# Three value buffers, gates copied by GpSimd, and the low halves of two weight blocks on VectorE, in the first stage of a hybrid decoder step

## The chip, the cores and the metric

One Trainium2 chip, eight cores. Every core runs the same program and branches to its own share of the tokens; the cores exchange nothing. The metric is the device time of the slowest core in microseconds, the median of three runs.

## What is computed

One layer of a decoder, for a prompt of 2048 tokens and eight samples of eight tokens each. Only the first lines of the layer matter here:

```python
a = rms_norm(x, g_mix_pre)
z = a @ w_in
qk_pre, v_m, o_m, gates, q_a, k_a, v_a = jnp.split(z, cuts, axis=-1)
...
h_a = dilated_attention_prompt(q_a, k_a, v_a, slopes)   # 6 heads x 64
h_m, C, n, m = mlstm_chunkwise(...)                     # 5 heads x 128, uses gates
```

`v_a`, `k_a` and `q_a` have 384 columns each, `gates` 10. An mLSTM, an output projection and a SwiGLU feed-forward part follow, each with its norm.

## The kernel before, in words

The kernel has four stages with a barrier between them: `stage_projections` (the one that is changed), `stage_attention`, `stage_mlstm`, `stage_mix_and_ffn`. Each core holds its own tokens and all those before them that its attention needs, as far as 2048 back. Core 7 has 160 own tokens, 1888 before them and 8 sample tokens: 17 tiles of up to 128 tokens, of which 11 are far (their values are needed by stride only), 4 near and 2 own.

Every float32 matrix product is made of three bf16 products of high and low halves (`three`, lines 248 to 252). So x and each block of weights is split: ScalarE writes the high half (a copy to bf16, line 230 for weights, 393 for x), another engine the low half (the difference, line 238 for weights, 457 for x). Weights come in two pieces a block through two raw buffers; the next piece may be loaded once `w_split` says that the low half of the one before is made (line 213).

The value loop, one step for each tile t, is written out by hand on every engine:
- SyncE loads the tile twice, features down (line 320, three buffers) and tokens down (line 326, two), and in step NT/2 the key weights.
- VectorE in step t: gain times x (452), the diagonal matrix of 1/rms for tile t − 3 (466), gates and values of tile t − 4 out of PSUM times 1/rms (479, 480), the low half of x (457), the low half of the values of tile t − 5 (486).
- ScalarE in step t: high half of x (393), squares of the token rows (398), the values' high half for tile t − 4 (415), the row of 1/rms for tile t − 7 (404); in two steps a piece of the key weights (437).
- TensorE in step t: 24 matmuls of 394 columns for values and gates (L250 to L252, `ps_v`, three banks), then the product that spreads 1/rms of tile t − 4 into a row (363, two banks). Value tile t waits for the rescaled values of tile t − 3.
- GpSimd in step t: mean square and power −0.5 for tile t (543, 545), the store of the far values of tile t − 5 to DRAM (551) or of own values to the output (554); in steps NT/2 + 3 and + 4 the low half of a piece of the key weights (566).

The rescaled values stand in two buffers `v_f`, their bf16 halves of far tiles in two buffers `v_far`; ScalarE waits at line 411 until the store of two tiles before has left the buffer. Then come the units: for each chunk of up to 512 tokens and each pair of heads 24 matmuls for keys, and at the end for queries (365 to 377); VectorE rescales (503, 501), ScalarE and VectorE make the halves (422, 514). GpSimd loads the far values back ordered by class (571), makes the low halves of the query weights (574) and stores the keys. `q_cls` holds the queries' halves, padded with zeros, which GpSimd writes at the start (558).

The lines that say who waits for whom around the values:

```python
pe.wait_ge(vf_done, t - 2)                                   # 347, TensorE, t >= 3
act.wait_ge(far_out[t % 2], 16 * (t // 2))                   # 411, ScalarE, t >= 2
pe.wait_ge(row_kept, t - 1)                                  # 362, TensorE, t >= 2
dve.wait_ge(rstd_done, t + 1)                                # 461, 471, VectorE
k.split_low(pool, Weights.K_A, [t - NT // 2 - 3], nc.gpsimd) # 566, GpSimd
```

Of the kernel before, what the change touches and what calls it, by code (L numbers as in the profile page):

```python
# [7 lines left out]
BF16 = mybir.dt.bfloat16  # L8
# [246 lines left out]
def stage_projections(k):  # L255


    nc, sh, d = k.nc, k.sh, k.d
    NT, XR, XT, DIAGS = sh.n_tiles, 3, 2, 4
    with ExitStack() as ctx:  # L260
        sb = lambda n, s, t=F32: ctx.enter_context(nc.sbuf_tensor(f"{sh.name}_{n}", s, t))
        pb = lambda n: ctx.enter_context(nc.psum_tensor(f"{sh.name}_{n}", [P, BANK], F32))
# [16 lines left out]

        x_in, tok_in = [k.early.x_first_in] + k.sems(*(f"p_x_in{i}" for i in range(1, XR))), k.sems(*(f"p_tok_in{i}" for i in range(XT)))  # L280
        (ident_in, power_set, ones_set, gates_set, scaled, x_high, x_low, squared, ms_done, rstd_done, diag_done, row_ready, row_kept, v_ready, vf_done,
         v_high, v_low, unit_ready, kf_done, k_high, k_low, q_zero) = k.sems(
            "p_ident_in", "p_power_set", "p_ones_set", "p_gates_set", "p_scaled", "p_x_high", "p_x_low", "p_squared", "p_ms_done", "p_rstd_done", "p_diag_done",
            "p_row_ready", "p_row_kept", "p_v_ready", "p_vf_done", "p_v_high", "p_v_low", "p_unit_ready", "p_kf_done", "p_k_high", "p_k_low",
            "p_q_zero")
        v_out, far_out, k_out = k.sems("p_v_out0", "p_v_out1"), k.sems("p_far_out0", "p_far_out1"), k.sems("p_k_out0", "p_k_out1")
        (class_in, new_in) = k.sems("p_class_in", "p_new_in")


# [21 lines left out]
        with nc.Block() as block:  # L311
# [76 lines left out]
            @block.scalar  # L388
            def _(act):
                def high(t):  # L390
                    s, n = sh.tiles[t]
                    act.wait_ge(scaled, t + 1)
                    nc.scalar.activation(k.x_hi[:, :, s:s + n], x_raw[t % XR][:, :, 0:n], ACT.Copy).then_inc(x_high, 1)

                def square(t):
                    n = sh.tiles[t][1]
                    act.wait_ge(tok_in[t % XT], 16 * (t // XT + 1))
                    nc.scalar.activation(x_tok[t % XT][0:n, :], x_tok[t % XT][0:n, :], ACT.Square,
                                         accum_out=sumsq[0:n, t:t + 1]).then_inc(squared, 1)

                def keep_row(t):
                    s, n = sh.tiles[t]
                    act.wait_ge(row_ready, t + 1)
                    nc.scalar.activation(k.rstd_row[:, s:s + n], ps_r[t % 2][:, 0:n], ACT.Copy).then_inc(row_kept, 1)

                def value_high(t):
                    n = sh.tiles[t][1]
                    act.wait_ge(vf_done, t + 1)
                    if t < sh.far_tiles:
                        if t >= 2:  # L410
                            act.wait_ge(far_out[t % 2], 16 * (t // 2))
# [3 lines left out]
                    nc.scalar.activation(to, v_f[t % 2][0:n, :], ACT.Copy).then_inc(v_high, 1)  # L415

                def unit_high(u):
                    act.wait_ge(kf_done, u + 1)
                    if u == k_units:
                        act.wait_ge(q_zero, 1)  # L420
                    for of, hi, lo in parts(u):
                        ins = nc.scalar.activation(hi, of, ACT.Copy)
                    ins.then_inc(k_high, 1)

                high(0)
                k.split_high(act, Weights.V_A)
                for t in range(NT + 7):
                    if 0 < t < NT:
                        high(t)
                    if t < NT:  # L430
                        square(t)
                    if 4 <= t < NT + 4:
                        value_high(t - 4)
                    if 7 <= t:
                        keep_row(t - 7)
                    if t in (NT // 2 + 2, NT // 2 + 3):
                        k.split_high(act, Weights.K_A, None, [t - NT // 2 - 2])
                for u in range(len(units)):
                    if u == 2:
                        k.split_high(act, Weights.Q_A, (v_ready, NT))  # L440
                    unit_high(u)

            @block.vector
            def _(dve):
# [23 lines left out]
                def value(t):  # L468
                    n = sh.tiles[t][1]
                    dve.wait_ge(v_ready, t + 1)  # L470
                    dve.wait_ge(rstd_done, t + 1)
                    if t >= 2:
                        dve.wait_ge(v_low, t - 1)
                    if t >= 2 and t - 2 >= sh.pre_tiles:
                        dve.wait_ge(v_out[t % 2], 16 * len([o for o in own_tiles if o <= t - 2 and o % 2 == t % 2]))
                    if t == 0:
                        nc.vector.memset(k.gates[:, :, :], 0.0).then_inc(gates_set, 1)
                        dve.wait_ge(gates_set, 1)
                    nc.vector.tensor_scalar(k.gates[0:n, t, :], ps_v[t % 3][0:n, D_A:D_A + N_GATES], k.rstd_tok[0:n, t:t + 1], None, ALU.mult)
                    nc.vector.tensor_scalar(v_f[t % 2][0:n, :], ps_v[t % 3][0:n, 0:D_A], k.rstd_tok[0:n, t:t + 1], None, ALU.mult).then_inc(vf_done, 1)  # L480

                def value_low(t):
                    n = sh.tiles[t][1]
                    dve.wait_ge(v_high, t + 1)
                    to = v_far[t % 2][0:n, :, :] if t < sh.far_tiles else k.v_near[0:n, t - sh.far_tiles, :, :]
                    nc.vector.tensor_tensor(to[:, 1, :], v_f[t % 2][0:n, :], to[:, 0, :], ALU.subtract).then_inc(v_low, 1)

                def unit(u):
                    j, c, p = units[u]
# [31 lines left out]
                for t in range(1, NT + 5):  # L521
                    if t < NT:
                        scale(t)
                    if 3 <= t < NT + 3:
                        diagonal(t - 3)
                    if 4 <= t < NT + 4:
                        value(t - 4)
                    if t < NT:
                        low(t)
                    if 5 <= t:  # L530
                        value_low(t - 5)
                for u in range(len(units)):
                    unit(u)
                    if u >= 1:
                        unit_low(u - 1)
                unit_low(len(units) - 1)

            @block.gpsimd
            def _(pool):
# [7 lines left out]
                def store_values(t):  # L547
                    s, n = sh.tiles[t]
                    if t < sh.far_tiles:
                        pool.wait_ge(v_low, t + 1)  # L550
                        pool.dma_start(v_dram[s:s + n, :], v_far[t % 2][0:n, :, :].rearrange("p i c -> p (i c)")).then_inc(far_out[t % 2], 16)
                    elif t >= sh.pre_tiles:
                        pool.wait_ge(vf_done, t + 1)
                        pool.dma_start(d["v_new"][s - sh.pre:s - sh.pre + n, :], v_f[t % 2][0:n, :]).then_inc(v_out[t % 2], 16)
# [12 lines left out]

                for i in range(2):
                    pool.wait_ge(far_out[i], 16 * len(range(i, sh.far_tiles, 2)))
                    pool.wait_ge(v_out[i], 16 * len([o for o in own_tiles if o % 2 == i]))  # L570
# [1762 lines left out]
```

## Time and profile before

| | us |
|---|---|
| runs | 761.43, 761.57, 764.33, median 761.57 |
| the profiled execution | 763.7 |
| its span on the slowest core, core 7 | 761.9 |
| TensorE busy in it | 668.8 (88%) |
| VectorE busy | 430.4 (56%) |
| ScalarE busy | 294.1 (39%) |
| GpSimd busy | 156.8 (21%) |

The profile is of one execution; times in it count from the first instruction of the core. TensorE appears as PE, its weight loads as PEld, VectorE as DVE, ScalarE as ACT, GpSimd as POOL, the queue of SyncE as SPq. PEclk is the granted clock of TensorE, 1.00 being 2.4 GHz and 0.50 being 1.2 GHz. In a list of instructions the columns are start, duration, engine, line, operation, result and operands, shape, and in brackets the idle time ahead of it with what ended it. Matmuls overlap, so their durations exceed their spacing.

### The profile page before, as it was taken

To read this page: it belongs to the slowest core of one execution; us is meant where nothing else is said; L and a number is where in the kernel's file an instruction comes from. 1 tells how busy PE (TensorE), PEld (TensorE's weight loads), DVE (VectorE), ACT (ScalarE), POOL (GpSimd) and SP (SyncE) were. 2 spreads that over 40 slices of the span, in tenths; PEclk is the share of its full clock that TensorE was granted. 3 is DMA by queue.
4 is the path that set the end of the run, shared out by engine and by line. 5 is a ranking of instruction groups with operands and counts; after the bars stand their busy time and mean duration, and the time that the engine had idled before them with its cause. 6 is when DMAs were issued, how large, how long until landed. Compare 5 with 4: busy or idle time off the path is not lost. (4 is left out here: it accounts for less than half of the span.)

```text
span 761.9 us, 13978 instructions; the slowest of 8 cores (705.9 to 761.9 us)
## 1 busy us (share of the span) xinstructions
PE 668.8 (88%) x5732; PEld 484.8 (64%) x5732; DVE 430.4 (56%) x850; ACT 294.1 (39%) x540; POOL 156.8 (21%) x197
## 2 busy tenths in 40 slices
PE   0489798999798889999999989999996869999894
PEld 0245464457587755676896556565654759999894
DVE  0587862333536553302424677777884458999762
ACT  0555641322343512201213333443444546667550
POOL 0243631300021200000000211212324353333211
PEclk9999998999757889979999999999995779999997
DMA  5599745200314242000203100202112736888931
GB/s 126 181 293 316 222 131 126 83 1 15 104 45 135 91 128 83 1 1 1 70 2 114 59 29 29 66 11 84 35 60 63 273 104 193 277 272 309 307 140 37
DMA packets 27475, 87.95 MB, mean 115 GB/s; under 512 B 5773, under 2 KB 9174, under 8 KB 27168
## 3 DMA queue, kind: packets, MB, share of 16 engines
q1 hardware_dynamic: 26054, 81.46, 33.4%
q0 software_dynamic: 1328, 5.32, 2.3%
q8 instruction: 51, 0.84, 0.5%
q14 instruction: 42, 0.34, 0.3%
HBM read 82.75 MB, written 4.01 MB: 114 GB/s over the span
## 5 line engine op out<-in xcount | busy, mean ns | idle before, releaser
L238 DVE TENSOR_TENSOR share_f_w_cut<-share_f_w_raw,share_f_w_cut 128x1024 bf16<-128x1024 f32 (+1 forms) x60 | 89.7, 1533 | 14.0 <-ACT share_f_w_cut L230 14.0
L250 PE MATMUL share_m_ps_u<-share_w_cut,share_x_hi 128*128 128x384 bf16 (+7 forms) x304 | 92.4, 304 | 2.9 <-PEq L196 2.7
L252 PE MATMUL share_m_ps_u<-share_w_cut,share_x_lo 128*128 128x384 bf16 (+7 forms) x304 | 92.2, 303 | 0.0
L251 PE MATMUL share_m_ps_u<-share_w_cut,share_x_hi 128*128 128x384 bf16 (+7 forms) x304 | 92.2, 303 | 0.0
L250 PE MATMUL share_f_ps<-share_f_h_in,share_f_w_cut 128*128 128x168 bf16 x352 | 79.0, 241 | 7.0 <-DVE share_f_h_in L2005 3.8
L251 PE MATMUL share_f_ps<-share_f_h_in,share_f_w_cut 128*128 128x168 bf16 x352 | 79.0, 241 | 0.0
L252 PE MATMUL share_f_ps<-share_f_h_in,share_f_w_cut 128*128 128x168 bf16 x352 | 78.9, 241 | 0.0
L250 PE MATMUL share_p_ps_v<-share_w_cut,share_x_hi 128*128 128x394 bf16 (+2 forms) x136 | 46.9, 345 | 36.2 <-DVE share_w_cut L238 29.2
L238 POOL TENSOR_TENSOR share_w_cut<-w_raw,share_w_cut 128x1536 bf16<-128x1536 f32 (+1 forms) x20 | 52.9, 2649 | 119.2 <-ACT share_w_cut L230 119.1
L250 PE MATMUL share_m_ps_u<-share_x_hi,share_w_cut 128*128 128x512 bf16 (+3 forms) x240 | 75.9, 321 | 0.7 <-ACT share_m_o_gate L1175 0.7
L252 PE MATMUL share_m_ps_u<-share_x_hi,share_w_cut 128*128 128x512 bf16 (+3 forms) x240 | 75.8, 321 | 0.0
L251 PE MATMUL share_m_ps_u<-share_x_lo,share_w_cut 128*128 128x512 bf16 (+3 forms) x240 | 75.8, 321 | 0.0
L230 ACT ACTIVATE share_f_w_cut<-share_f_w_raw 128x1024 bf16<-128x1024 f32 (+1 forms) x60 | 65.2, 1131 | 4.9 <-PE share_f_ps L252 4.1
L1490 DVE SCALAR_TENSOR_TENSOR hare_m_cache_then_chunks<-hare_m_cache_then_chunks,share_m_taps 128x512 f32<-128x512 f32 (+2 forms) x90 | 57.3, 637 | 8.1 <-ACT hare_m_cache_then_chunks L1217 5.8
L1411 DVE TENSOR_TENSOR share_m_gates_then_own<-share_m_ps_u,share_m_w_r 128x384 f32<-128x384 f32 (+3 forms) x30 | 14.7, 490 | 76.4 <-PE share_m_ps_u L252 76.3
L1198 ACT ACTIVATE share_m_vw<-share_m_gates_then_own 128x384 bf16<-128x384 f32 (+3 forms) x30 | 14.1, 472 | 93.5 <-DVE share_m_gates_then_own L1411 93.5
L251 PE MATMUL share_p_ps_v<-share_w_cut,share_x_hi 128*128 128x394 bf16 (+2 forms) x136 | 46.7, 343 | 0.0
L252 PE MATMUL share_p_ps_v<-share_w_cut,share_x_lo 128*128 128x394 bf16 (+2 forms) x136 | 46.6, 342 | 0.0
L250 PE MATMUL share_p_ps_k<-share_x_hi,share_w_cut 128*128 128x512 bf16 (+2 forms) x144 | 46.2, 327 | 0.0
L251 PE MATMUL share_p_ps_k<-share_x_lo,share_w_cut 128*128 128x512 bf16 (+2 forms) x144 | 46.2, 327 | 0.0
L252 PE MATMUL share_p_ps_k<-share_x_hi,share_w_cut 128*128 128x512 bf16 (+2 forms) x144 | 46.0, 326 | 0.0
L250 PEld LDWEIGHTS share_p_ps_v<-share_w_cut,share_x_hi 128*128 128x128 bf16 (+2 forms) x136 | 14.0, 103 | 46.6 <-issue 38.7
(320 smaller groups left out, 1678.8 us busy)
## 6 DMA issues: line engine op xcount, KB each, us to landing
share_f_w_raw<-in_weights SPq DMA_DIRECT2D x44, 512.0 KB, 5.1
share_f_w_raw<-in_weights SPq DMA_DIRECT2D x16, 704.0 KB, 6.3
share_p_x_tok_then_unit<-in_share_x_rows SPq DMA_DIRECT2D x15, 512.0 KB, 6.0
w_raw<-in_weights SPq DMA_DIRECT2D x10, 768.0 KB, 4.5
w_raw<-in_weights SPq DMA_DIRECT2D x14, 512.0 KB, 3.6
share_a_bias_then_probs<-in_share_bias SPq DMA_DIRECT2D x12, 379.0 KB, 3.0
share_p_x_raw<-in_share_x_turned SPq DMA_DIRECT2D x5, 512.0 KB, 6.9
x_first<-in_share_x_turned SPq DMA_DIRECT2D x5, 512.0 KB, 6.2
```

The costliest lines, as they stand in the source:

```text
L230: self.nc.scalar.activation(self.cut_of(j)[:, 0, half * n:half * n + n], buf[:, 0:n], ACT.Copy).then_inc(self.w_high, 1)
L238: (engine or self.nc.vector).tensor_tensor(cut[:, 1, half * n:half * n + n], self.raw(p)[0][:, 0:n], cut[:, 0, half * n:half * n + n], ALU ...
L250: pe.matmul(out, w_hi, x_hi, start=first, stop=False, skip_group_check=True)
L251: pe.matmul(out, w_hi, x_lo, start=False, stop=False, skip_group_check=True)
L252: return pe.matmul(out, w_lo, x_hi, start=False, stop=last, skip_group_check=True)
L1198: nc.scalar.activation(vw[0:n, 0, t, h0:h1, 0:HD_M], of, ACT.Copy).then_inc(v_high, 1)
L1411: nc.vector.tensor_tensor(to, of, w_r[0:n, t, h0:h1].unsqueeze(2).to_broadcast([n, h1 - h0, P]), ALU.mult).then_inc(vf_done, 1)
L1490: nc.vector.scalar_tensor_tensor(y[g % YS][:, 0:n], z[g % 2][:, i:i + n], taps[:, c, i:i + 1], y[g % YS][:, 0:n], ALU.mult, ALU.add).then_ ...
```

## The change

- `v_f` and the buffers for far values become three (`VR`). Two of the three `v_far` lie in the area of `q_cls`, whose zeroing moves to just before the far values are loaded back.
- Values and gates leave PSUM in one VectorE instruction of 394 columns; GpSimd copies the 10 gate columns to `gates` (`keep_gates`) and zeroes `gates` at the start instead of VectorE. VectorE waits for the copy of three tiles before.
- The low halves of the key weights are made by VectorE in the same two steps; those of the query weights by VectorE behind units 3 and 4.

```diff
-        v_f = [sb(f"p_v_f{i}", [P, D_A]) for i in range(2)]
-        v_far = [sb(f"p_v_far{i}", [P, 2, D_A], BF16) for i in range(2)]
+        v_f = [sb(f"p_v_f{i}", [P, D_A + N_GATES]) for i in range(VR)]
+        q_area = k.q_cls[:, :, :, :, :].rearrange("p i q a n -> p (i q a n)")
+        v_far = [q_area[:, i * 2 * D_A:(i + 1) * 2 * D_A].rearrange("p (i c) -> p i c", i=2) for i in range(2)] + [sb("p_v_far2", [P, 2, D_A], BF16)]
...
@@ scalar @@
-                        if t >= 2:
-                            act.wait_ge(far_out[t % 2], 16 * (t // 2))
-                        to = v_far[t % 2][0:n, 0, :]
+                        if t >= VR:
+                            act.wait_ge(far_out[t % VR], 16 * (t // VR))
+                        to = v_far[t % VR][0:n, 0, :]
...
@@ vector @@
-                    if t >= 2:
-                        dve.wait_ge(v_low, t - 1)
...
-                    if t == 0:
-                        nc.vector.memset(k.gates[:, :, :], 0.0).then_inc(gates_set, 1)
-                        dve.wait_ge(gates_set, 1)
-                    nc.vector.tensor_scalar(k.gates[0:n, t, :], ps_v[t % 3][0:n, D_A:D_A + N_GATES], k.rstd_tok[0:n, t:t + 1], None, ALU.mult)
-                    nc.vector.tensor_scalar(v_f[t % 2][0:n, :], ps_v[t % 3][0:n, 0:D_A], k.rstd_tok[0:n, t:t + 1], None, ALU.mult).then_inc(vf_done, 1)
+                    if t >= VR:
+                        dve.wait_ge(v_low, t - VR + 1)
+                        dve.wait_ge(gates_kept, t - VR + 1)
...
+                    nc.vector.tensor_scalar(v_f[t % VR][0:n, :], ps_v[t % 3][0:n, 0:D_A + N_GATES], k.rstd_tok[0:n, t:t + 1], None, ALU.mult).then_inc(vf_done, 1)
...
                     if 5 <= t:
                         value_low(t - 5)
+                    if t in (NT // 2 + 3, NT // 2 + 4):
+                        k.split_low(dve, Weights.K_A, [t - NT // 2 - 3])
                 for u in range(len(units)):
                     unit(u)
                     if u >= 1:
                         unit_low(u - 1)
+                    if u in (3, 4):
+                        k.split_low(dve, Weights.Q_A, [u - 3])
...
@@ gpsimd @@
+                def keep_gates(t):
+                    n = sh.tiles[t][1]
+                    pool.wait_ge(vf_done, t + 1)
+                    nc.gpsimd.tensor_copy(k.gates[0:n, t, :], v_f[t % VR][0:n, D_A:D_A + N_GATES]).then_inc(gates_kept, 1)
+
+                nc.gpsimd.memset(k.gates[:, :, :], 0.0).then_inc(gates_set, 1)
...
-                nc.gpsimd.memset(k.q_cls[:, :, :, :, :], 0.0).then_inc(q_zero, 1)
...
                     if t < NT:
                         inverse_rms(t)
+                    if 4 <= t < NT + 4:
+                        keep_gates(t - 4)
                     if t >= 5:
                         store_values(t - 5)
-                    if t in (NT // 2 + 3, NT // 2 + 4):
-                        k.split_low(pool, Weights.K_A, [t - NT // 2 - 3], nc.gpsimd)
...
+                nc.gpsimd.memset(k.q_cls[:, :, :, :, :], 0.0).then_inc(q_zero, 1)
                 pool.dma_start(k.v_class[0:sh.far_keys, :, :, :].rearrange("j r i c -> j r (i c)"),
                                v_dram.rearrange("(j r) c -> j r c", r=CLASSES)).then_inc(class_in, 16)
                 pool.dma_start(k.v_new[0:DEC_SEQ, :], d["v_new"][sh.own:sh.mine, :]).then_inc(new_in, 16)
-                k.split_low(pool, Weights.Q_A, engine=nc.gpsimd)
```

## Rows read from the trace of the kernel before

**Rows 1.** the cores: span and mean granted TensorE clock
```profile
core 4: 753.5 us, clock 0.944
...
core 7: 761.9 us, clock 0.922
```
**Rows 2.** who waited for whom, TensorE, 23 to 190 us, core 7
```profile
PE share_p_ps_v L250 <- DVE share_p_v_f L480: 7.0, 3, 4.2
PE share_p_ps_r L363 <- ACT share_rstd_row L404: 4.4, 4, 1.6
```
**Rows 3.** TensorE's instructions behind waits, in order of time, core 7
```profile
45.00 0.33 PE L250 MATMUL share_p_ps_v<-share_w_cut,share_x_hi 128*128 128x394 bf16 x1 [2.23 <-DVE share_p_v_f L480]
...
68.80 0.46 PE L363 MATMUL share_p_ps_r<-share_p_diag,share_p_ones 128*128 128x128 f32 x2 [1.25 <-ACT share_rstd_row L404]
...
87.03 0.49 PE L250 MATMUL share_p_ps_v<-share_w_cut,share_x_hi 128*128 128x394 bf16 x1 [4.24 <-DVE share_p_v_f L480]
...
116.93 0.46 PE L363 MATMUL share_p_ps_r<-share_p_diag,share_p_ones 128*128 128x128 f32 x2 [1.65 <-ACT share_rstd_row L404]
...
118.27 1.13 PE L363 MATMUL share_p_ps_r<-share_p_diag,share_p_ones 128*128 128x128 f32 x3 [0.88 <-ACT share_rstd_row L404]
```
**Rows 4.** stretches of 5 us, core 7: PE, PEld, DVE, ACT, POOL, PEclk, DMA, GB/s
```profile
45.00:50.00 5.00, 5.00 (x20) 2.51 (x21) 4.58 (x7) 3.37 (x7) 0.74 (x2) 0.66 0.91 301
...
65.00:70.00 5.00, 3.75 (x24) 2.13 (x22) 2.87 (x7) 2.03 (x4) 1.42 (x3) 1.00 1.04 337
...
85.00:90.00 5.00, 2.98 (x10) 1.41 (x11) 5.00 (x7) 1.30 (x5) 3.06 (x5) 0.66 0.65 210
...
120.00:125.00 5.00, 5.00 (x15) 1.86 (x14) 0.00 (x0) 0.00 (x0) 1.05 (x2) 0.58 0.82 197
```
**Rows 5.** VectorE's instructions, core 7
```profile
27.22 3.51 DVE L238 TENSOR_TENSOR share_w_cut<-w_raw,share_w_cut 128x1576 bf16<-128x1576 f32 x2 [0.18 <-ACT share_w_cut L230]
...
43.87 0.20 DVE L477 MEMSET share_gates<- 128x170 f32 x1
...
44.25 0.61 DVE L480 TENSOR_SCALAR share_p_v_f<-share_p_ps_v,share_rstd_tok 128x384 f32<-128x384 f32 x1
...
83.05 3.17 DVE L466 TENSOR_SCALAR share_p_diag<-share_ident,share_rstd_tok 128x128 f32<-128x128 f32 x1
...
89.54 3.12 DVE L466 TENSOR_SCALAR share_p_diag<-share_ident,share_rstd_tok 96x96 f32<-96x96 f32 x1
...
95.98 0.27 DVE L466 TENSOR_SCALAR share_p_diag<-share_ident,share_rstd_tok 128x128 f32<-128x128 f32 x1
...
99.93 0.27 DVE L466 TENSOR_SCALAR share_p_diag<-share_ident,share_rstd_tok 128x128 f32<-128x128 f32 x1
...
142.75 0.69 DVE L503 TENSOR_TENSOR share_p_x_tok_then_unit<-share_p_ps_k,share_rstd_row 128x512 f32<-128x512 f32 x1 [3.19 <-PE share_p_ps_k L252]
```
**Rows 6.** GpSimd's instructions, core 7
```profile
23.67 1.70 POOL L558 MEMSET share_q_cls<- 128x1920 bf16 x1
...
42.69 1.40 POOL L545 TENSOR_TENSOR share_rstd_tok<-share_p_meansq,share_p_power 128x1 f32<-128x1 f32 x1
...
83.02 3.11 POOL L238 TENSOR_TENSOR share_w_cut<-w_raw,share_w_cut 128x1536 bf16<-128x1536 f32 x1
...
89.42 3.17 POOL L238 TENSOR_TENSOR share_w_cut<-w_raw,share_w_cut 128x1536 bf16<-128x1536 f32 x1
92.67 3.43 POOL L543 TENSOR_SCALAR share_p_meansq<-share_p_sumsq 128x1 f32<-128x1 f32 x1
...
96.72 0.61 POOL L551 DMA_DIRECT2D share_v_far_rows<-share_p_v_far  x1
```
**Rows 7.** ScalarE's instructions, core 7
```profile
57.98 0.52 ACT L415 ACTIVATE share_p_v_far<-share_p_v_f 128x384 bf16<-128x384 f32 x1 [4.39 <-DMA share_v_far_rows<-share_p_v_far]
...
77.26 0.52 ACT L415 ACTIVATE share_p_v_far<-share_p_v_f 128x384 bf16<-128x384 f32 x1 [2.61 <-DMA share_v_far_rows<-share_p_v_far]
```
**Rows 8.** DMA issues, 23 to 105 us, core 7: KB each, median us to landing
```profile
share_v_far_rows<-share_p_v_far POOLq DMA_DIRECT2D x10, 192.0 KB, 5.8
```

More of the change, by code:

```diff
@@ L258, in stage_projections @@
     nc, sh, d = k.nc, k.sh, k.d
-    NT, XR, XT, DIAGS = sh.n_tiles, 3, 2, 4
+    NT, XR, XT, DIAGS, VR = sh.n_tiles, 3, 2, 4, 3
     with ExitStack() as ctx:
@@ L281, in stage_projections @@
         (ident_in, power_set, ones_set, gates_set, scaled, x_high, x_low, squared, ms_done, rstd_done, diag_done, row_ready, row_kept, v_ready, vf_done,
-         v_high, v_low, unit_ready, kf_done, k_high, k_low, q_zero) = k.sems(
+         gates_kept, v_high, v_low, unit_ready, kf_done, k_high, k_low, q_zero) = k.sems(
             "p_ident_in", "p_power_set", "p_ones_set", "p_gates_set", "p_scaled", "p_x_high", "p_x_low", "p_squared", "p_ms_done", "p_rstd_done", "p_diag_done",
-            "p_row_ready", "p_row_kept", "p_v_ready", "p_vf_done", "p_v_high", "p_v_low", "p_unit_ready", "p_kf_done", "p_k_high", "p_k_low",
+            "p_row_ready", "p_row_kept", "p_v_ready", "p_vf_done", "p_gates_kept", "p_v_high", "p_v_low", "p_unit_ready", "p_kf_done", "p_k_high", "p_k_low",
             "p_q_zero")
-        v_out, far_out, k_out = k.sems("p_v_out0", "p_v_out1"), k.sems("p_far_out0", "p_far_out1"), k.sems("p_k_out0", "p_k_out1")
+        v_out, far_out = k.sems(*(f"p_v_out{i}" for i in range(VR))), k.sems(*(f"p_far_out{i}" for i in range(VR)))
+        k_out = k.sems("p_k_out0", "p_k_out1")
         (class_in, new_in) = k.sems("p_class_in", "p_new_in")
@@ L409, in value_high @@
                     if t < sh.far_tiles:
-                        if t >= 2:
-                            act.wait_ge(far_out[t % 2], 16 * (t // 2))
-                        to = v_far[t % 2][0:n, 0, :]
+                        if t >= VR:
+                            act.wait_ge(far_out[t % VR], 16 * (t // VR))
+                        to = v_far[t % VR][0:n, 0, :]
                     else:
                         to = k.v_near[0:n, t - sh.far_tiles, 0, :]
-                    nc.scalar.activation(to, v_f[t % 2][0:n, :], ACT.Copy).then_inc(v_high, 1)
+                    nc.scalar.activation(to, v_f[t % VR][0:n, 0:D_A], ACT.Copy).then_inc(v_high, 1)
                 def unit_high(u):
@@ L471, in value @@
                     dve.wait_ge(rstd_done, t + 1)
-                    if t >= 2:
-                        dve.wait_ge(v_low, t - 1)
-                    if t >= 2 and t - 2 >= sh.pre_tiles:
-                        dve.wait_ge(v_out[t % 2], 16 * len([o for o in own_tiles if o <= t - 2 and o % 2 == t % 2]))
-                    if t == 0:
-                        nc.vector.memset(k.gates[:, :, :], 0.0).then_inc(gates_set, 1)
-                        dve.wait_ge(gates_set, 1)
-                    nc.vector.tensor_scalar(k.gates[0:n, t, :], ps_v[t % 3][0:n, D_A:D_A + N_GATES], k.rstd_tok[0:n, t:t + 1], None, ALU.mult)
-                    nc.vector.tensor_scalar(v_f[t % 2][0:n, :], ps_v[t % 3][0:n, 0:D_A], k.rstd_tok[0:n, t:t + 1], None, ALU.mult).then_inc(vf_done, 1)
+                    if t >= VR:
+                        dve.wait_ge(v_low, t - VR + 1)
+                        dve.wait_ge(gates_kept, t - VR + 1)
+                    if t >= VR and t - VR >= sh.pre_tiles:
+                        dve.wait_ge(v_out[t % VR], 16 * len([o for o in own_tiles if o <= t - VR and o % VR == t % VR]))
+                    nc.vector.tensor_scalar(v_f[t % VR][0:n, :], ps_v[t % 3][0:n, 0:D_A + N_GATES], k.rstd_tok[0:n, t:t + 1], None, ALU.mult).then_inc(vf_done, 1)
                 def value_low(t):
@@ L484, in value_low @@
                     dve.wait_ge(v_high, t + 1)
-                    to = v_far[t % 2][0:n, :, :] if t < sh.far_tiles else k.v_near[0:n, t - sh.far_tiles, :, :]
-                    nc.vector.tensor_tensor(to[:, 1, :], v_f[t % 2][0:n, :], to[:, 0, :], ALU.subtract).then_inc(v_low, 1)
+                    to = v_far[t % VR][0:n, :, :] if t < sh.far_tiles else k.v_near[0:n, t - sh.far_tiles, :, :]
+                    nc.vector.tensor_tensor(to[:, 1, :], v_f[t % VR][0:n, 0:D_A], to[:, 0, :], ALU.subtract).then_inc(v_low, 1)
                 def unit(u):
@@ L562, in _ @@
                         inverse_rms(t)
+                    if 4 <= t < NT + 4:
+                        keep_gates(t - 4)
                     if t >= 5:
                         store_values(t - 5)
-                    if t in (NT // 2 + 3, NT // 2 + 4):
-                        k.split_low(pool, Weights.K_A, [t - NT // 2 - 3], nc.gpsimd)
-                for i in range(2):
-                    pool.wait_ge(far_out[i], 16 * len(range(i, sh.far_tiles, 2)))
-                    pool.wait_ge(v_out[i], 16 * len([o for o in own_tiles if o % 2 == i]))
+                for i in range(VR):
+                    pool.wait_ge(far_out[i], 16 * len(range(i, sh.far_tiles, VR)))
+                    pool.wait_ge(v_out[i], 16 * len([o for o in own_tiles if o % VR == i]))
+                nc.gpsimd.memset(k.q_cls[:, :, :, :, :], 0.0).then_inc(q_zero, 1)
                 pool.dma_start(k.v_class[0:sh.far_keys, :, :, :].rearrange("j r i c -> j r (i c)"),
```

5 lines of the change are left out of this document (3 added, 2 removed).

## The prediction

> **What bounds the kernel now.** I read the cores first: core 7 ends last and core 4 follows 8.4 us behind [rows 1]. The change touches only the first stage, which core 7 is in from about 29 to 190 us; the stages behind it start at a barrier, so a microsecond won there should arrive at the end almost whole. The floor that the other cores set is core 4's, and core 4 wins from the same edits, so it does not cap the gain.
>
> Then the waits of TensorE in that stage. After its start there are two kinds: its value product waits for VectorE's rescaled copy out of PSUM (7.0 us in three waits), and the little product that spreads 1/rms into a row waits for ScalarE's copy of the row before (4.4 us in four) [rows 2]. In order of time [rows 3] they are 2.23 us at 45.0, 1.25 at 68.8, 4.24 at 87.0, about 0.5 at 93.5 (7.0 less 2.23 and 4.24), about 0.6 at 78 (4.4 less 1.25, 1.65 and 0.88), and 1.65 and 0.88 at 117 to 118. Between 45.00 and 87.03 TensorE does eight tiles of 128 tokens; less 6.1 us of waits and 1.7 of slow clock that is 34.2 us, **4.25 us a tile**. It is the bound of this stage, with holes in it.
>
> The windows show what a hole costs besides itself [rows 4]. Granted clock 0.66 over 5 us is 3.4 us at 1.2 GHz and the rest at 2.4, so 1.7 us are lost; this stands behind the 2.23 us wait and again behind the 4.24 us one (of whose 3.4 us a little falls in the wait, so I take 1.5). Behind the last waits it is 0.58 from 120 to 125, 2.1 us lost. Behind the 1.25 us at 68.8 the clock stays at 1.00.
>
> Who makes the 4.24? VectorE's diagonal at 83.05 takes 3.17 us and the next, at 89.54, 3.12, where that instruction takes 0.27 otherwise [rows 5]. Both run exactly over GpSimd's low half of the key weights (3.11 us from 83.02, 3.17 from 89.42) [rows 6]. Behind the diagonal stands the value copy that TensorE waits for. The Trainium skill, "SBUF — State Buffer", section "SBUF: two separate sides", says that a VectorE instruction with two SBUF inputs or in a two-port mode and a GpSimd instruction exclude each other for the whole instruction; the two diagonals agree with it.
>
> The rest is ScalarE: its bf16 copy of a far value tile waits for the store of two tiles before to leave the buffer, 4.39 us at 57.98 and 2.61 at 77.26 [rows 7], as such a store takes 5.8 us from issue to landing [rows 8], over a tile's time. Behind that wait on ScalarE stand the row copy that TensorE's small product needs, and the high half of x, for which VectorE waits in turn.
>
> **Part by part, core 7.**
> *Key weights split on VectorE instead of GpSimd.* Removed from VectorE's order: 3.17 + 3.12 − 2 × 0.27 = 5.75 us of blocking. Added: two pieces of 128x1536; the two of 128x1576 took 3.51 us together [rows 5], so 1.7 each, 3.4 in all, still between tiles 11 and 12. Net, VectorE's order gets 2.3 us shorter. Before, 5.75 us of excess became 4.24 + 0.5 = 4.7 us of TensorE waits, so about 1.0 us was covered. With 3.4 us of excess and that cover, 2.4 us of waiting would be left.
> *Three value buffers.* ScalarE then waits for the store of three tiles before; one more tile time (4.2 us) is more than the 4.39 us wait but for 0.2, and more than all others. So the 1.25 and 0.6 at 68.8 and 78 go. And the 2.61 us wait ahead of the weight split no longer pushes the high half of tile 11, so VectorE reaches its own splits up to 2.6 us sooner, which would cover the 2.4 just found. I don't give it whole, because the loads then have to come sooner too: a tile is 1.05 MB of x in two layouts and 0.19 MB of stores, at 4.25 us 290 GB/s, and the DMA engines are at 1.04 busy with 337 GB/s from 65 to 70 us [rows 4], with 1.57 MB of key weights on top. VectorE's own cycle is 3.95 us (diagonal to diagonal, 95.98 to 99.93 [rows 5]), so only 0.3 us a tile is there to catch up. Of the new wait I therefore take **1.5 us** (ends: 0, and 2.4 plus a slow-clock stretch of 1.7).
> *One rescaling of 394 columns, gates copied by GpSimd.* Removed from VectorE: 17 gate instructions and a memset. At the first tile both lie between 43.87, where the memset starts, and 44.25, where the value copy does [rows 5], on the path of the 2.23 us wait: it shrinks by 0.4. In a steady tile VectorE next waits for ScalarE's high half anyway, so what is saved there, under 0.2 a tile, is worth nothing. The added GpSimd copy (128x10) does not show in the trace: its bounds are the nearest rows [rows 6], the 128x1 power at 1.40, free or nearly, and the 128x1 mean square at 92.67 that took 3.43 beside a busy VectorE. I take the 1.40, the row of an undisturbed tile. VectorE needs it three tiles later (12 us), GpSimd's next 1/rms is needed three tiles later too; at 1.40 it is hidden and costs 0; at 3.43 it is rival C below. It may itself hold VectorE for 0.2 us, inside its wait for the high half.
> *Value buffers in the query area; its zeroing moved.* The 1.70 us memset [rows 6] goes from GpSimd's idle start to just behind the last store (about 120 us), ahead of the far values' reload. Its readers are the query units, the last of the stage, over 60 us on, and the reload, 1.7 us later, is used in the next stage: 0. Queued behind it on GpSimd are only the two reloads and the key stores near 182.
> *Query weights split on VectorE.* Two pieces of 1.7 us behind units 3 and 4; VectorE idles 3.19 us ahead of unit 3's rescaling [rows 5], waiting for TensorE, and TensorE has three PSUM banks: 0. Without that cover 3.4. The two mLSTM weight loads that wait for the split move by some us at most, far ahead of their use.
> *The end of the value loop.* The 1.65 and 0.88 us come from a chain PSUM, VectorE, ScalarE, TensorE for the last rows, which the change leaves: 0, but for the clock behind it.
>
> **Sum.** 0.4 + 1.25 + 0.6 + 4.24 + 0.5 + 1.5 (clock) = 8.5, less 1.5 = **7.0 us**. Against the profiled execution (763.7 us, span 761.9) that is 756.7; its time is 2.1 above the median shown (761.57), within the runs' range, so the median becomes 754.6. Bounds by the ends: 8.5 − 4.1 = 4.4 and 8.5. If the first wait, now 1.85 us, no longer lowers the clock, another 1.7.
>
> **Rivals.**
> *A, the wait moves and stays.* VectorE with 3.4 us more work of its own, or the loads, hold TensorE nearly as long as GpSimd did. For it: 0.3 us of room a tile and DMA engines near full. Against: VectorE's order gets 2.3 us shorter even so. Gain 0 to 4, 759.5 in the middle.
> *B, a clock that no longer falls.* Shorter waits keep 2.4 GHz at 45 or 118 us: 1.7 to 2 us more than the forecast's upper end, gain 9 to 12, about 751. For it, the 1.25 us wait passed without such a stretch; against, the first wait still is 1.85.
> *C, GpSimd becomes the pace, and slower than before.* The new copy reads SBUF just as VectorE turns to its low half. If each were held like the instruction at 92.67, GpSimd's tile would be 3.43 + 1.40 (power) + 0.61 (store issue) = 5.4 us without the mean square, against 4.25: 1.2 us over 13 tiles is 15 us; with all other waits gone 761.6 − 8.5 + 15 = 768. It decides from a copy of 2.2 us on. For it: the 3.43 [rows 6]. Against: that hold stands once in 17 tiles, behind a split that is gone. The exclusion that "SBUF — State Buffer" of the Trainium skill tells of, in the section named above, would bear on such a copy too, as it reads SBUF; by it alone each copy waits for one VectorE instruction at most, and C would need more.
> *D, nothing changes outside noise*, because in later stages the gain is lost to loads that now collide: the stages behind have their own barriers and order; I see no row for it.
>
> **Chances.** Forecast 0.62 (753 to 757.5), A 0.17, B 0.12, C 0.05, D 0.04. The range leaves out C, half of D and the ends of A and B: 750.5 to 759.5. About 0.5% (3.8 us) is what a measurement can tell from no change. Faster by more: forecast, B and a small part of A, 0.78. Within: most of A, and D, 0.16. Slower: 0.06.
>
> **What would show it.** Right: VectorE's diagonals all near 0.27; GpSimd with no 3 us instruction in the value loop; ScalarE's waits for stores gone or under 1 us; TensorE's waits at 68.8 and 78 gone, the one at 87 under 2 us; the first key product about 7 us earlier and the same distance at the end. Wrong: a wait of TensorE of over 3 us around tiles 10 to 13 (A), x loads that VectorE waits for (A, by DMA), GpSimd copies over 2.2 us with diagonals that wait for 1/rms (C), or a stage shorter by 7 us with an end that did not move (D).

## The result and the profile after

| | before | after |
|---|---|---|
| median of 4 runs | 762.95 us | 752.33 us |
| lowest, highest | 761.43, 768.86 | 750.88, 755.8 |
| the profiled execution | 763.7 | 750.88 |
| its span, core 7 | 761.9 | 749.1 |

The ratio is 0.9894, 95% interval 0.9857 to 0.993: a gain of 8.1 us of 763, where 7.0 were forecast with ends of 4.4 and 8.5. The forecast started from 761.57 us, the median of three of these four runs of the kernel before; the 752.33 now measured lies in its whole range (750.5 to 759.5), just below the narrow one (753 to 757.5). A ratio leaves out executions in which one die ran at a lower clock than the other, so it is not always the quotient of the medians (least of all in e11, where it rests on three of eight executions).

The cores after, with span and mean granted clock, against [rows 1]:

```profile
core 4: 746.0 us, clock 0.939
...
core 7: 749.1 us, clock 0.929
```

Core 7 still ends last. Its span fell by 12.8 us in this one pair of profiles, more than the medians say, and the stages show why: the first value product comes 2.0 us earlier, the value loop from there to VectorE's first key rescaling takes 92.2 us for 98.0, keys and queries 65.9 as before, attention 71.9 for 74.8, the mLSTM 326.6 for 326.8, the rest 165.3 for 167.3. What the change was meant for is the value loop, 5.8 us. It also took a zeroing out of the start and put the query splits among keys and queries; the other stages it does not touch.

Who waited for whom, TensorE, 23 to 190 us, core 7 (total us, times, longest), against [rows 2]:

```profile
PE share_p_ps_v L250 <- DVE share_p_v_f L479: 5.3, 5, 2.4
...
PE share_p_ps_r L365 <- ACT share_rstd_row L406: 2.1, 2, 1.6
PE share_p_ps_v L250 <- DVE share_x_lo L459: 0.4, 1, 0.4
```

TensorE's instructions behind waits, in order of time, against [rows 3]:

```profile
42.74 0.33 PE L250 MATMUL share_p_ps_v<-share_w_cut,share_x_hi 128*128 128x394 bf16 x1 [0.78 <-DVE share_p_v_f L479]
...
66.20 0.33 PE L250 MATMUL share_p_ps_v<-share_w_cut,share_x_hi 128*128 128x394 bf16 x1 [2.35 <-DVE share_p_v_f L479]
...
80.15 0.33 PE L250 MATMUL share_p_ps_v<-share_w_cut,share_x_hi 128*128 128x394 bf16 x1 [0.71 <-DVE share_p_v_f L479]
...
85.75 0.33 PE L250 MATMUL share_p_ps_v<-share_w_cut,share_x_hi 128*128 128x394 bf16 x1 [1.21 <-DVE share_p_v_f L479]
...
109.16 0.46 PE L365 MATMUL share_p_ps_r<-share_p_diag,share_p_ones 128*128 128x128 f32 x2 [1.59 <-ACT share_rstd_row L406]
```

The 4.24 us have become 0.71 and 1.21, the waits for ScalarE's rows at 68.8 and 78 are gone, the last pair stands as it stood. In their place is one new long wait, 2.35 us at 66.2. In all, with the last pair, TensorE waits 7.8 us against 11.4. Stretches of 5 us, columns as in [rows 4]:

```profile
45.00:50.00 5.00, 5.00 (x32) 2.90 (x31) 4.61 (x8) 3.11 (x5) 3.14 (x6) 1.00 1.00 306
65.00:70.00 5.00, 3.80 (x23) 2.27 (x24) 3.78 (x7) 2.71 (x6) 1.64 (x4) 1.00 1.03 281
85.00:90.00 5.00, 4.25 (x27) 2.66 (x28) 4.20 (x8) 3.71 (x7) 2.25 (x4) 1.00 0.91 297
110.00:115.00 5.00, 4.85 (x13) 2.35 (x14) 0.43 (x1) 0.65 (x4) 3.04 (x4) 0.50 0.16 52
```

Two of the three slow stretches are gone: the granted clock is 1.00 behind 45 and behind 85 us, where it was 0.66. Only behind the last waits does it still fall. VectorE's instructions, against [rows 5]:

```profile
64.09 1.23 DVE L454 TENSOR_TENSOR x_first<-x_first,gains 128x1024 f32<-128x1024 f32 x1 [3.89 <-DMA x_first<-in_share_x_turned]
...
76.38 1.75 DVE L238 TENSOR_TENSOR share_w_cut<-w_raw,share_w_cut 128x1536 bf16<-128x1536 f32 x1
...
79.19 0.28 DVE L468 TENSOR_SCALAR share_p_diag<-share_ident,share_rstd_tok 128x128 f32<-128x128 f32 x1
...
82.00 1.75 DVE L238 TENSOR_TENSOR share_w_cut<-w_raw,share_w_cut 128x1536 bf16<-128x1536 f32 x1
...
84.81 0.26 DVE L468 TENSOR_SCALAR share_p_diag<-share_ident,share_rstd_tok 96x96 f32<-96x96 f32 x1
```

A piece of the key weights costs VectorE 1.75 us, and the diagonals behind it 0.28 and 0.26 instead of 3.17 and 3.12. The first line is the cause of the wait at 66.2: VectorE stood 3.89 us for a tile of x that had not landed. GpSimd and ScalarE, in two lists (instructions; then waits from 23 to 125 us):

```profile
68.52 0.18 POOL L562 COPY share_gates<-share_p_v_f 128x10 f32<-128x10 f32 x1
...
76.85 1.33 POOL L562 COPY share_gates<-share_p_v_f 128x10 f32<-128x10 f32 x1
...
82.47 1.33 POOL L562 COPY share_gates<-share_p_v_f 128x10 f32<-128x10 f32 x1
...
112.89 1.70 POOL L580 MEMSET share_q_cls<- 128x1920 bf16 x1 [1.96 <-DMA out_share_v_new<-share_p_v_f]
```

```profile
ACT share_q_cls L417 <- DMA share_v_far_rows<-share_q_cls: 2.0, 2, 1.2
```

The zeroing of the query area now stands at 112.89. The gate copy takes 0.18 us undisturbed. The two of 1.33 end at 78.18 and 83.80, within 0.05 of VectorE's splits (78.13 and 83.75). ScalarE's waits for stores fell from 18.6 us to 2.0.

### The profile page after: what moved, and what is told of

It is laid out like the page before. It is cut to its first block and busy times, and to the rows that moved or that the text cites. A ratio compares the mean times of both kernels' runs of the same rounds, so it can differ in the third digit from the quotient of the medians.

```text
span 749.1 us, 13992 instructions; the slowest of 8 cores (704.2 to 749.1 us)
## 1 busy us (share of the span) xinstructions
PE 664.0 (89%) x5732; PEld 481.9 (64%) x5732; DVE 429.1 (57%) x836; ACT 294.2 (39%) x540; POOL 151.2 (20%) x211
## 5 line engine op out<-in xcount | busy, mean ns | idle before, releaser
L250 PE MATMUL share_m_ps_u<-share_w_cut,share_x_hi 128*128 128x384 bf16 (+7 forms) x304 | 92.2, 303 | 2.8 <-PEq L196 2.6
L251 PE MATMUL share_m_ps_u<-share_w_cut,share_x_hi 128*128 128x384 bf16 (+7 forms) x304 | 92.2, 303 | 0.0
L250 PE MATMUL share_p_ps_v<-share_w_cut,share_x_hi 128*128 128x394 bf16 (+2 forms) x136 | 46.0, 338 | 32.8 <-DVE share_w_cut L238 27.1
L238 POOL TENSOR_TENSOR share_w_cut<-w_raw,share_w_cut 128x1024 bf16<-128x1024 f32 (+1 forms) x16 | 39.8, 2491 | 101.4 <-ACT share_w_cut L230 101.4
L251 PE MATMUL share_p_ps_v<-share_w_cut,share_x_hi 128*128 128x394 bf16 (+2 forms) x136 | 45.5, 334 | 0.0
L250 PEld LDWEIGHTS share_f_ps<-share_f_h_in,share_f_w_cut 128*128 128x128 bf16 x352 | 34.8, 99 | 13.3 <-DVE share_f_w_cut L238 6.9
```

Of the source, the lines that this page charges most:

```text
L238: (engine or self.nc.vector).tensor_tensor(cut[:, 1, half * n:half * n + n], self.raw(p)[0][:, 0:n], cut[:, 0, half * n:half * n + n], ALU ...
L250: pe.matmul(out, w_hi, x_hi, start=first, stop=False, skip_group_check=True)
L251: pe.matmul(out, w_hi, x_lo, start=False, stop=False, skip_group_check=True)
```

## The experiments

Twelve kernels. "Load" is TensorE's wait near 66 us, "split" its waits behind the two weight pieces, "row" those for ScalarE's row ahead of 100 us. "Slow" is what TensorE lost between 55 and 100 us at a granted clock below 1.00, worked out as the prediction does it. "Loop" is the time from the first value product to VectorE's first key rescaling. All in us, on core 7, one profile each.

| kernel | ratio to before | 95% | load | split | row | slow | loop |
|---|---|---|---|---|---|---|---|
| before | 1 | | 0 | 4.8 | 1.8 | 1.8 | 98.0 |
| changed | 0.9894 | 0.9857–0.993 | 2.6 | 1.9 | 0 | 0 | 92.2 |
| e1 changed, again | 0.9887 | 0.984–0.9933 | 2.3 | 1.7 | 0 | 0 | 87.4 |
| e2 key split back on GpSimd | 0.9925 | 0.9894–0.9955 | 2.5 | 2.0 | 0 | 1.7 | 94.2 |
| e3 two buffers | 0.9956 | 0.9923–0.999 | 0 | 2.9 | 2.8 | 1.7 | 94.5 |
| e4 key weights after the loop | 0.987 | 0.9822–0.9918 | 0 | 0 | 0 | 0 | 89.7 |
| e5 before, key split moved alone | 0.9898 | 0.9833–0.9963 | 0 | 2.8 | 3.2 | 0 | 92.0 |
| e6 gates back on VectorE | 0.9896 | 0.9805–0.9988 | 3.0 | 1.9 | 0 | 0 | 90.1 |
| e7 query split back on GpSimd | 0.9906 | 0.9863–0.9949 | 1.8 | 1.8 | 0 | 0 | 90.6 |
| e8 key weights in the tail | 0.9796 | 0.9732–0.9861 | 0 | 0 | 0 | 0 | 83.6 |
| e9 splits in the tail, load in the middle | 0.9878 | 0.9829–0.9928 | 2.7 | 0 | 0 | 1.7 | 91.0 |
| e10 gates copied five times | 0.989 | 0.9848–0.9933 | 2.9 | 0 | 0 | 1.8 | 87.6 |
| e11 as e8, again | 0.982 | 0.9751–0.9888 | 0 | 0 | 0 | 0 | 88.6 |
| e12 before, with e8's placement | 0.9968 | 0.9927–1.001 | 0 | 0 | 4.4 | 0 | 93.6 |

The loop of one and the same kernel took 92.2 us in one profile and 87.4 in the other, so a difference of a few us between two loops says little by itself. Loops also differ by the first wait and by the clock behind the last ones.

**The changed kernel again**, unedited.

> The changed kernel once more, as the measure for the three beside it. If what the first comparison showed is the value loop's and nothing else, it is 6 to 8 us faster than the kernel before (0.990 to 0.992). Core 7's stretch from TensorE's first value product to VectorE's first key rescaling is 92 us (98.0 before). If the start-up (2.0 us earlier in the profile after) and the attention stage (2.8 us shorter) belong to the change too, they stand here again, and the ratio is nearer 0.984; if they are the chance of one execution they do not.

It came to 753.65 against 762.16 us. Its load wait is 2.27 us behind a 4.5 us wait of VectorE for x, its split waits 0.45 and 1.21. There is no first-tile wait and no stretch below 1.00 up to 125 us. So the loop took 87.4 us, where 92 were expected, and yet the span was 754.1, as attention took 80.6 us (clock 0.61).

**The key split back on GpSimd.**

```diff
-                    if t in (NT // 2 + 3, NT // 2 + 4):
-                        k.split_low(dve, Weights.K_A, [t - NT // 2 - 3])
@@ gpsimd @@
+                    if t in (NT // 2 + 3, NT // 2 + 4):
+                        k.split_low(pool, Weights.K_A, [t - NT // 2 - 3], nc.gpsimd)
```

> The changed kernel with the low halves of the key weights back on GpSimd. If GpSimd's split is the main loss before, by blocking VectorE for 5.75 us against the 3.5 us that the split costs on VectorE, two diagonals (or low halves) of VectorE take 3 us again, TensorE waits 3 to 4 us more than in the changed kernel, and the time is 2 to 5 us above the changed kernel's. Rival: the buffers made the gain, the blocking is covered by them; then it is within 1 us of the changed kernel.

755.57 us. The blocking came back, this time on VectorE's low half of x instead of the diagonal (both engines' instructions, 78 to 89 us):

```profile
77.94 3.12 POOL L238 TENSOR_TENSOR share_w_cut<-w_raw,share_w_cut 128x1536 bf16<-128x1536 f32 x1
78.97 3.17 DVE L459 TENSOR_TENSOR share_x_lo<-x_first,share_x_hi 128x1024 bf16<-128x1024 f32 x1 [0.93 <-ACT share_x_hi L395]
...
84.38 3.11 POOL L238 TENSOR_TENSOR share_w_cut<-w_raw,share_w_cut 128x1536 bf16<-128x1536 f32 x1
84.87 3.72 DVE L459 TENSOR_TENSOR share_x_lo<-share_mix,share_x_hi 128x1024 bf16<-128x1024 f32 x1 [0.41 <-ACT share_x_hi L395]
```

But TensorE waited only once for it, 2.04 us, where before it was 4.8. Two things cover the rest. With three buffers ScalarE no longer trails (2.9 us of waits for stores). And TensorE itself was slow just before, which let VectorE catch up:

```profile
65.00:70.00 5.00, 3.96 (x14) 1.95 (x15) 3.91 (x8) 3.11 (x6) 1.45 (x4) 0.66 1.02 291
```

That stretch is worth 1.7 us, so without it the wait could have been up to 3.7 us (an estimate).

**Two buffers instead of three.**

```diff
-    NT, XR, XT, DIAGS, VR = sh.n_tiles, 3, 2, 4, 3
+    NT, XR, XT, DIAGS, VR = sh.n_tiles, 3, 2, 4, 2
...
-        v_far = [...] + [sb("p_v_far2", [P, 2, D_A], BF16)]
+        v_far = [...]
```

> The changed kernel with two value buffers. If ScalarE's waits for the stores were worth what the prediction gave them (1.25 and 0.6 us of TensorE waits and the head start ahead of the splits, 2.6), it is 2 to 4.5 us above the changed kernel, and ScalarE waits for stores 10 us or more in all. Rival: the loads bound this stretch anyway (VectorE waited 3.9 us for x at 64 us in the changed kernel), the third buffer only lets a wait for x stand where a wait for a store stood; then it is within 1 us.

758.44 us, the largest loss of any single undo, a little over the 2 to 4.5 us that were expected. ScalarE's waits, 23 to 125 us:

```profile
ACT share_q_cls L417 <- DMA share_v_far_rows<-share_q_cls: 13.9, 6, 4.0
```

The row waits are back, 2.33 us at 61.7 among them, and the load wait is gone: the third buffer trades the one for the other.

**Key weights behind the loop**: loaded in step NT − 1, high halves in NT + 1 and NT + 2, low halves in NT + 2 and NT + 3.

```diff
-                    if t == NT // 2:
+                    if t == NT - 1:
                         k.load_weights(sp, Weights.K_A)
```

> The changed kernel with the key weights loaded in the last step of the loads and split behind the last tile, where VectorE and ScalarE wait for TensorE. If the loads (1.57 MB of weights amid x) and VectorE's 3.5 us make the waits that are left in the middle (2.35, 0.71 and 1.21 us of TensorE), these go: 3 to 4.5 us below the changed kernel, with VectorE never waiting over 1 us for x behind tile 4. Rival: the weights now come too late for the first key product (the load takes some 7 us from the last step, two splits of 1.5 and 1.75 behind it); then TensorE waits at the first key product and it is the same or slower.

754.35 us, not the 3 to 4.5 us below the changed kernel that were expected (0.987 against 0.9887). All waits of TensorE between 50 and 100 us are gone. VectorE's wait for x is 0.8 us. At the end a row wait of 0.53 us became 2.20, and 0.2 for the weights came in; the loop is 89.7 us.

**The key split alone, in the kernel before.**

```diff
@@ vector @@
+                    if t in (NT // 2 + 3, NT // 2 + 4):
+                        k.split_low(dve, Weights.K_A, [t - NT // 2 - 3])
@@ gpsimd @@
-                    if t in (NT // 2 + 3, NT // 2 + 4):
-                        k.split_low(pool, Weights.K_A, [t - NT // 2 - 3], nc.gpsimd)
```

> The kernel before with one edit: the low halves of the key weights on VectorE. By what undoing it cost (0.9925 against 0.9887, some 2.9 us) and by the prediction's sum without the buffers (5.75 us of blocking against 3.5 us of work, with the clock behind it), 1 to 3 us faster than before (0.996 to 0.999), with no diagonal over 1 us and ScalarE's waits for stores still 12 us or more. Rival: it helps only together with the buffers, since ScalarE's waits hold the same tiles; then the ratio is 1.000 within 0.3%.

756.1 us, faster than the 0.996 to 0.999 that were expected. The split waits fell to 1.61 and 1.23, but row waits of 1.77, 0.43 and 1.00 take their place: 6.0 us in the middle against 6.65. Its ratio says more than that, at a granted clock in attention (0.73) that this edit cannot set, and with an interval from 0.983 to 0.996; how much of it is the edit stays open.

**The gates back on VectorE** (own instruction, no copy on GpSimd), and **the query split back on GpSimd** (behind the reload of the far values, as before the change). The gates' edit:

```diff
-                        dve.wait_ge(gates_kept, t - VR + 1)
...
+                    nc.vector.tensor_scalar(k.gates[0:n, t, :], ps_v[t % 3][0:n, D_A:D_A + N_GATES], k.rstd_tok[0:n, t:t + 1], None, ALU.mult)
```

> The changed kernel with the gates rescaled on VectorE again (17 instructions of 0.22 us, 0.14 apart) and no copy on GpSimd. The prediction gave the edit 0.4 us at the first tile and nothing after it: within 1 us of the changed kernel (0.987 to 0.991), and VectorE's cycle stays at 3.95 us. Rival: VectorE's cycle grows by 0.14 us a tile and the wait in the middle by as much for each of some eight tiles: 1 to 2 us above it.

> The changed kernel with the low halves of the query weights back on GpSimd. Nothing on TensorE's path waits for them: within 1 us of the changed kernel, the stretch from the first key rescaling to the attention stage is 65.9 us either way. Rival: the split holds one of VectorE's rescalings or low halves for up to 3.3 us and TensorE then waits for a bank; then that stretch is longer by over 1 us.

756.47 us (0.9896, 0.9805 to 0.9988) and 754.96 us (0.9906, 0.9863 to 0.9949): neither is told from the changed kernel, though the intervals are 14 and 7 us wide. In the first VectorE's cycle is 3.95 us as before, so the rival of a longer cycle falls. In the second GpSimd's two pieces take 6.83 us from 128.65, and keys and queries still take 65.90 us, as in every profile of this study.

**Key weights in the tail of the loop.**

```diff
-                    if t == NT // 2:
+                    if t == NT - 2:
                         k.load_weights(sp, Weights.K_A)
...
-                    if t in (NT // 2 + 2, NT // 2 + 3):
-                        k.split_high(act, Weights.K_A, None, [t - NT // 2 - 2])
+                    if t in (NT, NT + 1):
+                        k.split_high(act, Weights.K_A, None, [t - NT])
```

and the low halves in the same two steps on VectorE.

> The changed kernel with the key weights loaded one step earlier than in the run with late key weights, their high halves in ScalarE's steps NT and NT + 1 and the low halves in VectorE's, where both wait for TensorE 3 to 4 us a step. There, the two pieces at steps NT + 1 and NT + 2 held the last rows (TensorE's wait of 2.20 us). If that was all that ate its gain, the waits behind the last value tile are 1.6 and 0.5 us as in the changed kernel, none stands in the middle, and the value loop from the first value product to the first key rescaling is 87 to 89 us; the time is 2 to 4 us below the changed kernel. Rival: what the loop gives the attention stage takes back by its clock; then the loop is as short but the time within 1 us of the changed kernel.

749.69 us, the best of all, with a loop of 83.6 us where 87 to 89 were expected. TensorE's waits, 23 to 110 us:

```profile
PE share_p_ps_r L365 <- ACT share_rstd_row L406: 2.5, 2, 2.0
PE share_p_ps_v L250 <- DVE share_p_v_f L479: 0.6, 1, 0.6
```

**Only the splits in the tail**, the load left in step NT/2; the other edits as above.

> The changed kernel with the splits of the key weights at the end of the value loop, as in the best run so far, but their load where it was, amid the loads of x. It tells the load from VectorE's own work. If the load is what makes TensorE wait behind tile 8, VectorE again waits about 4 us for x near 64 us and TensorE 1.8 to 2.4 us right behind it, and only the 0.7 and 1.2 us waits behind the splits go: middle waits 2.3 us, loop 86 to 89 us. If VectorE's 3.5 us made the first one too, none is left.

752.27 us. VectorE's waits from 40 to 110 us, and what TensorE waited for:

```profile
DVE x_first L454 <- DMA x_first<-in_share_x_turned: 4.8, 2, 4.3
```

```profile
68.42 0.49 PE L250 MATMUL share_p_ps_v<-share_w_cut,share_x_hi 128*128 128x394 bf16 x1 [2.73 <-DVE share_p_v_f L479]
```

So the load wait belongs to the 1.57 MB of key weights on the queue of the x tiles: it stands without the splits here, and goes with the load in e4 and e8. The two smaller waits are gone with the splits, but this run does not show that the splits made them. Behind its load wait TensorE ran below 1.00 (first two lines), and so it did in e10 (last two), which keeps the splits in the middle and has no wait behind them either:

```profile
65.00:70.00 5.00, 2.27 (x10) 1.17 (x9) 3.29 (x5) 2.43 (x5) 0.18 (x1) 0.84 1.04 324
70.00:75.00 5.00, 5.00 (x27) 2.87 (x26) 4.64 (x8) 2.70 (x7) 3.48 (x5) 0.82 0.99 306
...
65.00:70.00 5.00, 3.64 (x13) 1.83 (x14) 4.52 (x8) 3.46 (x7) 2.21 (x8) 0.68 1.01 288
70.00:75.00 5.00, 5.00 (x32) 3.01 (x30) 4.28 (x6) 5.00 (x10) 3.40 (x9) 0.97 1.00 360
```

A slow stretch of TensorE and a split wait can stand in for each other, I take it, as VectorE gains on TensorE in the one and loses in the other. In the sum nothing was won: 2.7 + 1.7 us, against 4.5 and 3.9 in the changed kernel, and the loop of 91.0 us misses the expected 86 to 89.

**Gates copied five times**, four times into a place that nobody reads.

```diff
+                    for i in range(4):
+                        nc.gpsimd.tensor_copy(spare[0:n, 4 * t + i, :], v_f[t % VR][0:n, D_A:D_A + N_GATES])
```

> The changed kernel with four more GpSimd copies of the gates for every tile, into a place that nobody reads. One copy took 0.18 to 1.33 us. If GpSimd has room, VectorE's cycle stays near 3.95 us and the time within 1 us of the changed kernel. By rival C of the prediction (GpSimd as the pace from 2.2 us of copying a tile on) five copies of 0.8 on the mean are 4 us a tile, GpSimd's tile is over 5 us, VectorE's diagonals wait for 1/rms, and the time is 5 to 15 us above it.

0.989 (0.9848 to 0.9933). GpSimd's instructions in one tile:

```profile
76.10 2.79 POOL L564 COPY share_p_spare<-share_p_v_f 128x10 f32<-128x10 f32 x4
78.84 0.18 POOL L565 COPY share_gates<-share_p_v_f 128x10 f32<-128x10 f32 x1
```

GpSimd keeps up even so: VectorE's cycle stayed 3.95 us and no diagonal waited for 1/rms. In tiles away from the weight splits the five copies take about 1.4 us together. Rival C falls.

**The tail placement again**, and **the same placement in the kernel before**, with two buffers (the low halves of the key weights are then made by VectorE there too).

> The kernel with the key weights loaded in step NT - 2 and split in the tail, once more on the same chip as the next one. Loop 83 to 88 us on core 7 with no wait of TensorE in its middle, ratio 0.977 to 0.985. Its attention stage on core 7 took 82.0 us at a mean clock that was low; if that follows from the start of the stage and not from the kernel, it is between 70 and 82 us this time.

> The kernel before with this placement of the key weights alone: two value buffers, gates and query weights as before. If the key weights are most of it, the middle has only the waits of ScalarE's rows (under 3 us in all), and the ratio is 0.984 to 0.992. If the third buffer is needed beside it, ScalarE's waits for stores (16 to 19 us) hold VectorE as before and the ratio is above 0.992.

The first gave 0.982 (0.9751 to 0.9888); its profile has one wait of 2.33 us at 46 us with a slow stretch behind it (0.71), none from there to 100, and attention took 71.4 us. The second gave 0.9968 (0.9927 to 1.001): the split and load waits are gone there too, but ScalarE waits 21.9 us for stores, and TensorE waits 6.0 us from 50 to 100 us, 4.4 of them for rows and 1.65 for values.

## Why the prediction was right, and where it was not

**The sign and the size** came out: 7.0 us forecast, 8.1 measured. The composition did not, and that the total still fits is in part luck, as the terms below show.

**GpSimd's block** went as forecast: diagonals of 0.28 and 0.26, pieces of 1.75 for the 1.7 of the estimate. "SBUF — State Buffer" of the Trainium skill, section "SBUF: two separate sides", tells of a lock that one of the two engines holds for a whole instruction; where VectorE's has two SBUF inputs it is so only against a GpSimd instruction that reads SBUF, as both did here. The trace agrees both ways round: in e2 VectorE's low half of 1.23 us took 3.17 and 3.72 beside GpSimd's 3.1, and in the changed kernel the copy of 0.18 us took 1.33 and ended with VectorE's split. But the edit's share was over-sized: I set all of 4.24 + 0.5 against it. With the key split moved alone (e5) 2.8 of those 4.8 us are left, with everything but the key split (e2) 2.0, or up to 3.7 without the slow stretch ahead of it; with both 1.7 to 1.9. For that one wait the savings of 2.0 and 2.8 don't add up to the 3 us saved together, unless e2's is taken without that stretch (1.1). For all that TensorE loses between 50 and 100 us, waits and slow clock together, they do add, as far as single profiles tell: 8.4 us before, 6.3 in e2 and 6.0 in e5, and 4.5, 3.9, 4.9, 3.6 and 4.7 in the five profiles that have both (changed, e1, e6, e7, e10). That is 2.1 and 2.4 us saved alone and about 4.1 together.

**The third buffer** ended the row waits, as forecast (1.25 + 0.6). Undone it costs some 0.6% (0.9894 to 0.9956), the key split some 0.3%, together 0.9 of the 1.1% won. The intervals of both overlap the changed kernel's and each other's, so which is worth more is not settled.

**The step that failed is the new wait, the 1.5 us.** It was mis-sized: the middle of the loop shows 2.6 + 1.9 = 4.5 us, in e1 3.9. I had its two causes, VectorE's splits and loads that have to come sooner, but let 1.5 stand for both. The loads alone are 1.8 to 3.0 us in every profile that has three buffers and the load in the middle, and none in the two-buffer ones (e3, e5), where ScalarE's waits held the loop back and covered the load. That is rival A's mechanism, with its sign of x loads that VectorE waits for, at 2.4 to 3 us more than forecast.

**The clock gave it back.** I counted 1.5 us for one stretch; the stretch behind 45 us went as well (1.7 by the same working), which was half of rival B. So holes gave 11.4 − 7.8 = 3.6 us and not 5.5, and the clock about 3.2 and not 1.5: 6.8, beside the loop's measured 5.8. Here lies the luck. Between 50 and 100 us, where the edits act, about 4 us were won of the 6.6 forecast for it; at the first tile, where 0.4 was forecast, the pair shows 1.0 us of waits and 1.7 of clock, and e11 has a wait of 2.33 us there and a stretch at 0.71 with the same edits. The clock's part isn't tied to an edit: at the first waits e1, e2 and e5 keep 1.00 with no wait, 1.79 and 1.86 us, and e2 has its 0.66 at 65 to 70 us instead. Nor is it tied to the length of a wait alone: 2.23 and 2.33 us near 45 us were followed by a slow stretch, 2.27 and 2.35 near 66 us were not. So about half of the 8.1 us is accounted for by the waits and the slow stretch between 50 and 100 us; where the other half comes from, single profiles can't say.

**The first tile's 0.4 us** can't be measured: that wait lies between 0 and 2.3 us among profiles with the same edits there (0.78, 0, and 2.33 in e11). The query split, the zeroing and the gates at nothing: e6 and e7 do not contradict it, within intervals 14 and 7 us wide. The zeroing was undone in no run; with it at its new place keys and queries took 65.9 us as before. Two readings were off without consequence. 34.2 us over eight tiles are 4.28 us a tile and not 4.25 (e1, at 1.00, shows 4.23). And the 1.40 us of GpSimd's power, taken for an undisturbed tile, is 0.75 in the middle of the loop.

**The rest of the 12.8 us** of the profiled pair can't be told from chance. The first value product comes between 26.2 and 29.6 us with the zeroing gone from the start and between 28.2 and 29.5 with it; attention takes 70 to 82, in code that is the same in all.

## What to carry to other kernels

When a hole in a loop has two causes in a row, here an engine held by another's instruction and one waiting for a store, don't price a cure by that hole alone. Its loss moves to other waits and to slow stretches of the clock, so add up all that the engine in front loses over the whole stretch (8.4, 6.3, 6.0 and about 4.3 us here). A loop that no longer waits asks for its loads sooner, so look at what else is on that queue at that time: moving the bulk load and its splits to where the inputs have run out (e8, e11: 0.9796 and 0.982) was worth nearly as much again as the whole change. That holds only with the third buffer in place (e12: 0.9968), and a step later (e4: 0.987) the gain can't be told. The intervals of e8 and e11 overlap those of the changed kernel, which did not run beside them. And read a gain of 1% in ratios of many runs, as one pair of profiles showed 12.8 us where 8 are real.

## What I had not expected of the hardware

The attention stage, in code that no kernel here touches, took from 70.0 to 82.0 us on core 7, at a mean granted clock of 0.73 to 0.59 over it. The two longest, 80.6 (e1) and 82.0 (e8), stand behind value loops that ran at 1.00 throughout; but the loops of e5 and e6 did too and their attention took 70.4 and 70.0. What sets it stays open. It is larger than what most of these edits are worth.

Small GpSimd instructions did not hold VectorE to any price that shows: five copies a tile instead of one left its cycle at 3.95 us, while a 128x1536 subtraction held it for 1.9 and 2.5 us at a time (e2).

The other way round, GpSimd can be held for more than one instruction of VectorE, and rival C was argued against with one at most. In the kernel before, the mean square of 3.43 us at 92.67, 0.18 in other tiles, ends at 96.10 behind three VectorE instructions in a row:

```profile
93.24 1.21 DVE L457 TENSOR_TENSOR share_x_lo<-share_mix,share_x_hi 128x1024 bf16<-128x1024 f32 x1
94.37 0.54 DVE L486 TENSOR_TENSOR share_p_v_far<-share_p_v_f,share_p_v_far 128x384 bf16<-128x384 f32 x1
94.84 1.21 DVE L452 TENSOR_TENSOR share_p_x_raw<-share_p_x_raw,gains 128x1024 f32<-128x1024 f32 x1
```
